# FFN's first down block with its last input tile taken last, and another tile order in the recurrence's out-projection

**Profiler page.** One profiled execution on the slowest core, in us unless ns is written; L12 is line 12 of the kernel. 1 busy time (PEld: TensorE's weight loads), 2 busy tenths in 40 slices (PEclk: granted clock), 3 DMA queues, 4 the chain that ended last, 5 costly groups with the idle time before them and its releaser, 6 DMA issues.

```text
span 2296.2 us, 35914 instructions
## 1 busy us (share of the span) xinstructions
PE 2136.3 (93%) x14402; PEld 1942.9 (85%) x14402; DVE 1223.6 (53%) x1787; ACT 894.9 (39%) x1373; POOL 174.1 (8%) x242
## 2 busy tenths in 40 slices
PE   7999889799999998999978889899899999999996
PEld 5777667599999997999967789897799999999995
DVE  1343550433223323476679956623576667676777
ACT  0032430422111212433455545313456666665654
POOL 2011220000000000000024400000200000000011
PEclk9999999899999999899979989999799999999998
DMA  5226672752223301122255532123467777777783
GB/s 149 74 71 211 198 244 56 312 183 88 80 64 90 97 26 58 38 92 73 68 171 171 179 104 74 55 74 119 151 213 260 241 251 233 250 253 240 232 278 119
DMA packets 288981, 340.81 MB, mean 148 GB/s; under 512 B 10727, under 2 KB 243479, under 8 KB 288811
## 3 DMA queue, kind: packets, MB, share of 16 engines
q1 hardware_dynamic: 276262, 293.38, 40.8%
q0 software_dynamic: 12096, 45.16, 5.2%
q10 hardware_dynamic: 504, 0.60, 0.1%
HBM read 292.04 MB, written 47.06 MB: 148 GB/s over the span
## 4 chain that ended last, share of the span: by engine, by line
PE 41%; DVE 7%; issue 1%; ACT 1%; DVEq 0%; ACTq 0%
PE ps L1456 9%; PE ps L1472 9%; PE ps L1358 9%; PE ps L1458 7%; PE ps L1459 2%; PE ps L1429 1%; PE ps L1261 1%; DVE arena L2358 1%; DVE ring L2390 1%; PE ps L1347 1%; DVE ring L2391 1%; DVE arena L2417 1%; DVE arena L2425 0%; DVE arena L2401 0%; PE ps L1393 0%
## 5 line engine op out<-in xcount | busy, mean ns | idle before, releaser
L1456 PE MATMUL ps<-xgs,blk_hi 128*128 128x384 f32 x1232 | 244.4, 337 | 2.7 <-DVE xgs L2585 2.7
L2237 DVE TENSOR_TENSOR fw_l<-ring,fw_h 128x1024 fp32r<-128x1024 f32 (+1 forms) x60 | 79.7, 1331 | 287.9 <-ACT fw_h L1707 287.9
L1456 PEld LDWEIGHTS ps<-xgs,blk_hi 128*128 128x128 f32 x1232 | 219.3, 190 | 3.6 <-issue 3.0
L1707 ACT ACTIVATE fw_h<-ring 128x1024 fp32r<-128x1024 f32 (+1 forms) x60 | 68.6, 1146 | 391.2 <-PE ps L1154 336.1
L2580 DVE TENSOR_TENSOR blk_lo<-arena,blk_hi 128x2048 fp32r<-128x2048 f32 (+1 forms) x96 | 192.9, 2017 | 12.8 <-ACT blk_hi L1886 12.8
L1458 PEld LDWEIGHTS ps<-xgs,blk_lo 128*128 128x128 f32 x1408 | 182.5, 192 | 0.0
L1458 PE MATMUL ps<-xgs,blk_lo 128*128 128x192 f32 x1408 | 182.4, 272 | 0.0
L1886 ACT ACTIVATE blk_hi<-arena 128x2048 fp32r<-128x2048 f32 (+1 forms) x96 | 162.1, 1699 | 29.7 <-DMA arena<-in_moe_w 29.7
L866 PE MATMUL ps<-xT,ring 128*128 128x288 f32 x640 | 158.5, 411 | 2.8 <-DVEq L2021 1.9
L866 PEld LDWEIGHTS ps<-xT,ring 128*128 128x128 f32 x640 | 122.8, 192 | 37.4 <-DVEq L2021 2.0
L1472 PE MATMUL ps<-blk_hi,hs 128*128 128x512 f32 x528 | 150.1, 393 | 0.0
(11 more groups left out here) (508 smaller groups left out, 4064.1 us busy)
## 6 DMA issues: line engine op xcount, KB each, us to landing
arena<-in_moe_w SPq DMA_DIRECT2D x72, 1024.0 KB, 5.5
ring<-in_moe_w SPq DMA_DIRECT2D x48, 1024.0 KB, 5.4
ring<-in_ssd_w_in SPq DMA_DIRECT2D x48, 512.0 KB, 4.7
ring<-in_ffn_w SPq DMA_DIRECT2D x44, 512.0 KB, 5.2
ring<-in_cache_k SPq DMA_DIRECT2D x64, 256.0 KB, 3.0
arena<-in_cache_v SPq DMA_DIRECT2D x48, 256.0 KB, 3.0
arena<-in_moe_w SPq DMA_DIRECT2D x24, 512.0 KB, 4.2
sorted_x<-ring POOLq DMA_DIRECT2D x1, 10752.0 KB, 33.2
```

The source lines that it names most:

```text
L1456: mmul(o[:, 0:2 * CAP], wh[:, k, :], xgs[:, k, :, :].rearrange("p u n -> p (u n)"), start=(k == 0), stop=False)
L1707: f(fw_h[:, n % RAW, 0:K, :], ring[:, m % RAW, 0:K, (n % 2) * P:(n % 2 + 1) * P], ACT.Copy).then_inc(w_hi, 1)
L2237: tt(fw_l[:, n % RAW, 0:K, :], ring[:, m % RAW, 0:K, (n % 2) * P:(n % 2 + 1) * P], fw_h[:, n % RAW, 0:K, :].bitcast(F32), ALU.subtract).th ...
```

**Timings so far.**

| | us |
|---|---|
| time, median of 3 (lowest to highest) | 2290.82 (2288.97 to 2293.78) |
| span of the profiled execution | 2296.2 |
| TensorE busy in the span | 2136.3 (93%) |
| weight loads (PEld, overlapping) | 1942.9 (85%) |
| VectorE busy | 1223.6 (53%) |
| ScalarE busy | 894.9 (39%) |

**Task.**

```python
def swiglu(x, w1, w3, w2):                       # the FFN, 1024 -> 2816 -> 1024
    return (jax.nn.silu(x @ w1) * (x @ w3)) @ w2

# the recurrence's mixer (SSD), its end: y has 2048 channels in 8 groups
    y = y.reshape(Bn, L, SSD_INNER) * jax.nn.silu(z.astype(F32))
    yg = y.reshape(Bn, L, SSD_GROUPS, SSD_INNER // SSD_GROUPS)
    yg = yg * lax.rsqrt(jnp.mean(jnp.square(yg), -1, keepdims=True) + RMS_EPS)
    y = (yg.reshape(Bn, L, SSD_INNER) * norm_g).astype(x.dtype)
    return y @ w_out, h_last, conv_new           # w_out: 2048 -> 1024
```

**Patch.** In the FFN, the first weight tile of the first down block of each round now runs its three products over hidden tiles 0 to 9, then waits for hidden tile 10 and runs its three products on that. In the out-projection, the 16 weight tiles come in another order: output tiles 0, 1, 2, 3 on the first half of the channels, then 0, 1, 2, 3 on the second; after that output tiles in pairs (4, 5 on the first half, 4, 5 on the second; 6, 7 the same). The weight blocks are loaded in that order, each block's two tiles now standing next to each other. Four PSUM bank pairs serve the output tiles instead of three.

```diff
             if i < XT:
                 return i // 2, i % 2
-            j, q, h = (i - XT) // 4, (i - XT) % 4 // 2, i % 2
-            return NZ + 2 * j + h, q
+            return NZ + (i - XT) // 2, i % 2
+
+        def out_block(m):
+
+            n = m - NZ
+            return (n % 2, n // 2) if n < 4 else (2 + (n - 4) // 2, n % 2)
+
+        def out_tile(i):
+
+            j, h = out_block(z_tile(i)[0])
+            return 2 * j + i % 2, h
...
         def z_bank(t):
-            return (0, 2, 6)[t % 3]
+            return (0, 2, 6)[t % 3] if t < XT else (2, 6, 0, 4)[t % 4]
...
             for m in range(1, NZ + KD):
-                j, h = (m - NZ) // 2, (m - NZ) % 2
+                j, h = out_block(m)
...
                 if v == FET:
-                    pe.wait_ge(f_hid, FET * (r + 1))
+                    pe.wait_ge(f_hid, FET * (r + 1) - 1)
                 K, a_h, a_l = (KD, xf_h, xf_l) if v < FET else (FET, hid_h, hid_l)
                 for j in range(2):
                     u = 2 * v + j
                     pe.wait_ge(w_lo, 2 * RAW + 1 + u + TILES * r)
+                    if v == FET and j == 0:
+                        for ks in (range(FET - 1), (FET - 1,)):
+                            if len(ks) == 1:
+                                pe.wait_ge(f_hid, FET * (r + 1))
+                            for q, (w, a) in enumerate(((fw_h, a_h), (fw_l, a_h), (fw_h, a_l))):
+                                for k in ks:
+                                    for h in range(2):
+                                        last = mmul(ps[:, 4 * (n % 2) + h, 0:HALF], w[:, u % RAW, k, :], a[:, k, HALF * h:HALF * (h + 1)],
+                                                    start=(q == 0 and k == 0), stop=(q == 2 and k == K - 1))
+                        last.then_inc(w_used, 1)
+                        continue
...
-            for t in range(KD):
-                if t < 3:
-                    pe.wait_ge(free["z"], XT + t - 2)
-                else:
-                    pe.wait_ge(free["l6"], t - 2)
-                for h in range(2):
-
-                    def ready(low, k):
-                        if t == 0 and k % 2 == 0:
-                            pe.wait_ge(yl_ok if low else yh_ok, 4 * h + k // 2 + 1)
-                        return (y_l if low else y_h)[:, 8 * h + k, :]
-                    z_products(XT + 2 * t + h, z_bank(XT + t), h == 0, h == 1, ready)
-                    if t == 0 and h == 0:
-                        z_sums(NZ - 1)
+            for i in range(XT, NZT):
+                t, h = out_tile(i)
+                if h == 0:
+                    if t < 3:
+                        pe.wait_ge(free["z"], XT + t - 2)
+                    elif t == 3:
+                        pe.wait_ge(z_rt, NZ)
+                    else:
+                        pe.wait_ge(free["l6"], t - 3)
+
+                def ready(low, k):
+                    if t == 0 and k % 2 == 0:
+                        pe.wait_ge(yl_ok if low else yh_ok, 4 * h + k // 2 + 1)
+                    return (y_l if low else y_h)[:, 8 * h + k, :]
+                z_products(i, z_bank(XT + t), h == 0, h == 1, ready)
+                if i == XT:
+                    z_sums(NZ - 1)
...
-            for t in range(KD):
-                for i in (XT + 2 * t + 3, XT + 2 * t + 4):
-                    if i < NZT:
-                        z_rest(i)
-                dve.wait_ge(w_used, USED0 + XT + 2 * t + 2)
-                y = halves(xT[:, t, :])
-                stt(y, y, ALPHA, banks(z_bank(XT + t)), ALU.mult, ALU.add).then_inc(ln_ready if t == KD - 1 else free["l6"], 1)
+            for i in range(XT, NZT):
+                if i + 3 < NZT:
+                    z_rest(i + 3)
+                t, h = out_tile(i)
+                if h:
+                    dve.wait_ge(w_used, USED0 + i + 1)
+                    y = halves(xT[:, t, :])
+                    stt(y, y, ALPHA, banks(z_bank(XT + t)), ALU.mult, ALU.add).then_inc(ln_ready if t == KD - 1 else free["l6"], 1)
```

**Outcome.** The kernel now needs 1.0% less time.

The changed kernel takes 2267.52 us (median of 4 runs, 2257.33 to 2271.22); the kernel before took 2289.89 us beside it. The ratio is 0.9897, with a 95% interval of 0.9871 to 0.9922: 23.6 us less, 17.9 to 29.5 (the two medians are 22.4 us apart). The time lies in the range that was forecast, 3.5 us above the 2264.0 us of the forecast.

The account below looks back on a forecast made before the run. The prediction took TensorE to bound both changed places; 14.8 us from the FFN and 12 us from the out-projection sum to 26.8 us, taking 2290.8 to 2264.0 us, range 2259 to 2271.

Parts of the forecast that it names:

- The FFN term: FFN, first down block of each round: two pauses of about 7.4 us each, clock included, should go, 14.8 us.
- the 60 products put in front would outlast the wait: FFN pauses: ten tiles, two halves, three products make 7.9 us of work against 5.2 us of waiting.
- the clock's fall belongs to the pause: FFN: after 5.18 us idle the clock drops to 0.84, the next 22 products need 5.62 us; a pause costs 7.4.
- The out-projection term: Out-projection, wait for the second half of the normalised tokens: 11.5 us lost plus about 1 of low clock; 12 us gained.
- the second half would be ready some 20 us after the first tile starts: Out-projection: four tiles, 25 us of work, stand before the first use of the second half, ready after some 20 us.
- The 0.5 us that I left for the fourth tile's weights: Out-projection: ScalarE converts these weights only after the second half, about when TensorE gets there, so 0.5 us stays.
- the loads, each now behind both tiles of a block, would stall TensorE: Out-projection: six later weight blocks each stall TensorE 5 us, 30 us lost, 2294 us; slower by over 0.2% had 0.02.
- the low clock would stay without the pauses: The pauses go but the low clock stays: the gain would be 19 us; no chance of its own given.
- the sum: Whole kernel: the FFN and out-projection gains add to 26.8 us, taking 2290.8 to 2264.

**Why the prediction was right.**

**Main cause.** At three places TensorE waited for the last piece of an operand of its products, and each place now has enough independent work in front of it. In the FFN the wait for the last hidden tile, 5.18 us of idle time in each of two rounds, is gone: the FFN went from 446.4 to 430.7 us. In the out-projection the wait for the second half of the normalised tokens, 9.05 us in two pieces of which the longer is 7.04, is gone: z with the out-projection went from 233.4 to 221.7 us. With the waits went the low clock behind them. That is 27.4 us between the first traces of the two kernels; the time fell by 23.6 us (ratio 0.9897, 0.9871 to 0.9922). A second trace of the kernel before has 444.0 and 232.0 us for the two stages, but 1.2 and 1.0 us of the difference lie at the FFN's start and in z, where nothing was changed. With these set apart the two places are worth 14.5 and 11.4 us by the second trace, 15.7 and 11.8 by the first.

**The FFN term**, 14.8 us from two pauses of 7.4, was right: 14.5 to 15.7 us, 7.2 to 7.9 a pause. That the 60 products put in front would outlast the wait held: the last hidden tile was ready 5.3 us after the block began and was used at 8.0. That the clock's fall belongs to the pause, and is part of its price, was argued from rows then and has been shown since: with products of no use filling the pause and the wait left alone, the next 22 products took 3.13 us in place of 5.62 (5.04 in the second trace). The Trainium skill, "TensorE: Matmul & The Clock Gate", section "HAM oscillation — how this bites in real kernels", states of a kernel that waits for DMA between its tiles of work that the wait throttles the engine again, so that the next tile starts slow; this trace agrees, 5.62 against 3.13 us, for a wait on VectorE.

**The out-projection term**, 12 us, was right: 11.3 to 11.8. Its step that the second half would be ready some 20 us after the first tile starts, while four tiles are 25 us of work, held: 19.3 us, and TensorE came to it 27.3 us after. With only two tiles in front a wait of 2.98 us and its low clock were left, and z with the out-projection took 225.4 us. The 0.5 us that I left for the fourth tile's weights was not needed.

**The ways in which it could have failed.** That the loads, each now behind both tiles of a block, would stall TensorE did not happen: it waits for no weights in the stage. That the low clock would stay without the pauses (a gain of 19 us) did not happen in these two stages: 1.00 is granted where 0.84 and 0.82 were.

**The step that was mis-sized** is the sum, which took it that the rest of the kernel keeps its time: 26.8 us forecast, 23.6 measured, 17.9 to 29.5. The interval holds the forecast, so the shortfall itself isn't clear of the noise, and that the total came so near is partly luck: two traces of the kernel before are 10.2 us apart. What the traces do show is that other stages moved. The scan of the recurrence, which runs the same instructions, took 201.2 us in both traces of the changed kernel and 197.9 and 196.3 in those of the kernel before. The windows show it as clock (the kernel before, first trace; then the changed kernel; in each the scan, then the gather).

```profile
1141.60:1339.50 197.90, 157.31 (x1198) 129.09 (x1197) 167.56 (x281) 95.60 (x238) 69.61 (x32) 0.90 0.56 167
1620.70:1646.80 26.10, 23.31 (x81) 17.99 (x81) 10.13 (x15) 5.89 (x7) 12.68 (x11) 0.70 0.59 208
```

```profile
1127.20:1328.40 201.20, 161.48 (x1199) 132.82 (x1197) 167.50 (x281) 95.53 (x238) 69.62 (x32) 0.87 0.55 164
1598.20:1618.40 20.20, 17.53 (x80) 13.68 (x80) 9.95 (x16) 5.13 (x6) 12.66 (x11) 0.92 0.68 249
```

VectorE, ScalarE and GpSimd did the same work in the same time; the granted clock was 0.90 and 0.87 in the scan. In the gather it was 0.70 and 0.92, which made the first trace of before 5.8 us long there: the span of the first pair of traces tells 29.7 us of gain, that of the second trace of before 19.5. This also bears on the parts. Each alone, the FFN's reordering and the out-projection's, took only 7.8 us off the time, and each of those kernels, too, had a scan of 201.4 or 201.5 us. If each part alone pays that lengthening and the whole pays it once, the parts' sum falls short of the whole, as 15.6 does of 23.6; but it is then short by some 4 us and not 8, the intervals of the parts are 9 us wide, and this rests on one trace of each, so it is argued and not shown. Why the changed kernel came to the longer scan in both its traces stays open. The instructions ahead of the scan do not settle it alone: the kernel with only the out-projection changed had 201.5 us, and the one with two tiles in front, the same up to that stage, 196.3.

**What to carry to other kernels.**

When one product needs an operand that is made just in time, do first the products that don't, until their work exceeds the wait: here 8 us in front of 5.2, and 27 in front of 19, while two tiles in place of four left 3 us. Price such a wait with the slow products behind it, here 2 to 2.5 us on top of 5.2 idle. Read the gain from the stage that was changed, in two traces of each kernel; the span of one pair told 29.7 us, of another 19.5, for a gain of 23.6.

**What the runs showed of the hardware.**

The same FFN products, at a granted clock of 1.00, ran at one of two paces: 1390 of them in 185 us (133.1 ns apiece) in the changed kernel, 1426 (129.7 ns) with the FFN part alone, and 1425 in the middle stretch of a kernel whose FFN is untouched. In the two traces that hold both paces a wait of TensorE lies between the stretches: with the out-projection's change alone 827 products went through in 110 us before the first pause (133.0 ns apiece), and 1425 in 185 us behind it. Over an FFN of 3168 products the two paces are some 11 us apart (an estimate), nearly half of the whole gain. What sets the pace was not found.

The clock's fall and rise differ between runs of one kernel: the gather, 81 products in the windows, kept TensorE busy 23.31 us in one trace of the kernel before and 17.62 in the other, at 0.70 and 0.92. The Trainium skill, "TensorE: Matmul & The Clock Gate", section "What's actually happening", calls the slow start of a kernel run-variable, the same kernel having measured 6, 11 or 14 slow products; the traces agree, in the middle of a kernel too, and here it moved a stage by 5.6 us.

This shows in the whole time. Of 28 runs of the kernel before with their clock on record, 15 had a mean granted clock of 0.968 to 0.971 and took 2284.26 to 2291.13 us; 13 had 0.963 to 0.966 and took 2291.74 to 2302.40 us. The first trace of that kernel belongs with the second kind (0.965), the second trace with the first (0.969). Against the median of the one kind, 2288.33 us, the nine runs of the changed kernel (median 2268.38) gain 20 us, against that of the other, 2297.14, they gain 29: 23.6 us is the gain over the mixture.
